# The last quarter of a GLU in two parts of 128 channels, and a norm's sums on VectorE

### What does this kernel compute?

```python
proj = h @ w_in[l]                        # (B, S, 8192)
q_in, f_logit, i_in, o_gate, glu_v, glu_g, gate_a, gate_b = jnp.split(proj, IN_SPLITS, axis=-1)
# mixer A
o = hgrn2_recurrence(q, k, v, g)
o = rms_norm(o, hg_norm_g[l]).reshape(bsz, seq, HG_VWIDTH)
o = (o * jax.nn.silu(o_gate.astype(jnp.float32))).astype(dtype)
y_a = o @ w_hg_out[l]
# mixer B
u = glu_v * jax.nn.sigmoid(glu_g)
u = causal_depthwise_conv(u, conv_w[l], conv_b[l])          # 31 taps
u = jax.nn.silu(layer_norm(u, conv_ln_g[l], conv_ln_b[l]))
y_b = u @ w_conv_out[l]
# merge, and the channel mixer
mixed = jax.nn.sigmoid(gate_a) * y_a + jax.nn.sigmoid(gate_b) * y_b
h = layer_norm(DEEPNORM_ALPHA * h + mixed @ w_out[l], ln1_g[l], ln1_b[l])
ffn_g, ffn_u = jnp.split(h @ w_ffn_in[l], [FFN_HIDDEN], axis=-1)
h = layer_norm(DEEPNORM_ALPHA * h + (jax.nn.silu(ffn_g) * ffn_u) @ w_ffn_out[l], ln2_g[l], ln2_b[l])
```

### Which lines change?

The last quarter's GLU units take two blocks of frames and 128 channels each: the first 16 units make the first 128 channels of all blocks, the next 16 the other 128, in 16 matmuls of 256 columns per unit instead of 8 of 512, and two products on VectorE instead of one. The weight block is packed for that. The sixteen convolution units of quarter 2 run beside the first 24 units, and the first eight of quarter 3, whose channels are complete by then, beside the last 8. Eight convolution units stand alone at the end instead of sixteen, so the thread has 136 units instead of 144, paced evenly over 28 steps. The load of the tap table now runs ahead across the quarters. In the convolution norm, the running sums of tile 2 alone are added on VectorE instead of GpSimd.

```diff
--- before.py
+++ after.py
@@ -34,6 +34,8 @@
 CLEAD = 4
 TAILM = 4
 MA = 0
+QSPLIT = 24
+CW = 1.0
 TAILN = 1
 TBIAS = 0
 NW1 = 12
@@ -677,6 +679,23 @@
                 glu_done[0] = blk + 1
                 return
             ps = newps("c")
+            if q == 3:
+                e, b0 = divmod(blk, NBLK // 2)
+                sg = rot("sg", sg1)
+                for i in range(2):
+                    b = 2 * b0 + i
+                    mmg([(ps[:, i * 256:(i + 1) * 256], xT[:, b // 4, kc, b % 4 * 128:b % 4 * 128 + 128],
+                          W[:, kc, e * 256:(e + 1) * 256], kc == 0, kc == 7) for kc in range(8)])
+                act(sg[:].rearrange("p (a b) -> p a b", a=2), ps.rearrange("p (a b) -> p a b", a=2)[:, :, 128:256],
+                    AF.Tanh, scale=0.5)
+                for i in range(2):
+                    b = 2 * b0 + i
+                    stt(ub[par][:, e * 32:(e + 1) * 32, 1 + b, :], quad(sg[:, i * 128:(i + 1) * 128]), 1.0,
+                        quad(ps[:, i * 256:i * 256 + 128]), ALU.add, ALU.mult, er=[("u", par, "z")] + [("u", par, b)] * e,
+                        wkeys=[("u", par, b, e)] + [("u", par, b)] * (1 - e))
+                relps("c", ps)
+                glu_done[0] = q * NBLK + blk + 1
+                return
             mmg([(ps, xT[:, blk // 4, kc, blk % 4 * 128:blk % 4 * 128 + 128], W[:, kc, :], kc == 0, kc == 7) for kc in range(8)])
             sg = rot("sg", sg1)
             act(sg[:], ps[:, 256:512], AF.Tanh, scale=0.5)
@@ -707,7 +726,7 @@
                         rh = T[:, ti + 128:ti + 158] if tail else T[:, ti:ti + 128]
                         lst.append((o, lh, rh, not tail, bool(tail)))
             mmg(lst, rk=ks(T[:], u[:, g * CG // 4:(g + 1) * CG // 4]) + [("u", q % 2, "z")] +
-                [("u", q % 2, b) for b in range(NBLK)])
+                [("u", q % 2, b) if q < 3 else ("u", 1, b, g // 8) for b in range(NBLK)])
             P.ops[-1]["dur"] = 0.48
             ys = yst[G % 3]
             if NBLK < 32:
@@ -720,22 +739,30 @@
                 dst = bass.AP(ys_h, (G * CG + jj) * S, [[128, n], [4 * S, 4], [1, 128]])
                 dma("sp", dst, ys[r0:r0 + n], f"y{G % 3}_{jj}", wr=[("ys", G, jj)], nbytes=1.0)
             relps("c", ps)
-            if g + 2 < CG:
-                conv_load(q, g + 2)
+            if G + 2 < 4 * CG:
+                conv_load(*divmod(G + 2, CG))
 
         def c_thread():
-            for q in range(5):
-                if q > 0:
-                    conv_load(q - 1, 0)
-                    conv_load(q - 1, 1)
-                for k in range(NBLK if q < 4 else CG):
-                    if q < 4:
-                        glu_unit(q, k)
-                    if q > 0:
-                        for g in range(CG):
-                            if (g + 1) * (NBLK if q < 4 else CG) // CG - 1 == k:
-                                conv_unit(q - 1, g)
+            for q in range(4):
+                if q == 1:
+                    conv_load(0, 0)
+                    conv_load(0, 1)
+                n = 0
+                for k in range(NBLK):
+                    glu_unit(q, k)
+                    if q == 0:
+                        todo = 0
+                    elif q < 3:
+                        todo = (k + 1) * CG // NBLK
+                    else:
+                        todo = min(CG, (k + 1) * CG // QSPLIT) + max(0, (k + 1 - QSPLIT) * 8 // (NBLK - QSPLIT))
+                    while n < todo:
+                        conv_unit(*divmod((q - 1) * CG + n, CG))
+                        n += 1
                     yield
+            for g in range(8, CG):
+                conv_unit(3, g)
+                yield
 
         c8 = lambda a: a.rearrange("p (c t) -> p c t", t=64)
         flat = lambda a: a.rearrange("p a t -> p (a t)")
@@ -896,14 +923,19 @@
             assert ok or not force, b
             if ok:
                 w1q.pop(0)
-                w1chunk(b, k, ((("so", "ln")[k % 2], step_no[0] - 1) if step_no[0] > 1 else ("u", 0, 8)))
+                w1chunk(b, k, ((("so", "ln")[k % 2], step_no[0] - 1) if step_no[0] > 1 else ("u", 0, 7)))
             return ok
 
         def w1_flush(b):
             while any(x[0] == b for x in w1q):
                 w1_next(True)
 
-        NUNIT = 4 * NBLK + CG
+        NUNIT = 4 * NBLK + 8
+
+        def units_at(f):
+            w = 4 + (4 * NBLK - 4 + 8 * CW) * f
+            return min(NUNIT, w, 4 * NBLK + max(0.0, w - 4 * NBLK) / CW)
+
         CEND = NSTEP - CLEAD
         ct = c_thread()
         done = [0]
@@ -989,8 +1021,8 @@
                     sq = rot("scr2", sc)
                     act(sq[:], cpre[:, j, :], AF.Square, bias=cb[:, j:j + 1])
                     if j:
-                        tt_(S1[:], cpre[:, 0, :] if j == 1 else S1[:], cpre[:, j, :], ALU.add, eng="pool")
-                        tt_(S2[:], prev[:] if j == 1 else S2[:], sq[:], ALU.add, eng="pool")
+                        tt_(S1[:], cpre[:, 0, :] if j == 1 else S1[:], cpre[:, j, :], ALU.add, eng="dve" if i == 2 else "pool")
+                        tt_(S2[:], prev[:] if j == 1 else S2[:], sq[:], ALU.add, eng="dve" if i == 2 else "pool")
                     prev = sq
                     yield
                 b1, b2 = scb
@@ -1182,7 +1214,7 @@
                     for _ in range(2 * 8 // NST):
                         if w1q:
                             w1_next()
-            start, target = done[0], min(NUNIT, 4 + (NUNIT - 4) * (s + 1) / CEND)
+            start, target = done[0], units_at((s + 1) / CEND)
             nstage, k = 8.0, 0
             for _ in pair(s):
                 k += 1
@@ -1287,8 +1319,9 @@
     for p in range(4):
         w1.append(blk([sl(w_in, p * 256, 256), sl(w_in, 1024 + p * 256, 256)]))
         w1.append(blk([sl(w_in, 3072 + p * 256, 256), sl(w_in, 2048 + p * 256, 256)]))
-    for q in range(4):
+    for q in range(3):
         w1.append(blk([sl(w_in, 4096 + q * 256, 256), sl(w_in, 5120 + q * 256, 256)]))
+    w1.append(blk([sl(w_in, 4096 + h * 1024 + 768 + e * 128, 128) for e in range(2) for h in range(2)]))
     w2 = []
     for j in range(8):
         w2.append(blk([sl(w_in, 6144 + j * 128, 128), sl(w_in, 7168 + j * 128, 128), sl(w_hg, j * 128, 128),
```

### What did one profiled run look like?

One profiled execution on the slowest core, in us unless ns is written; L12 is line 12 of the kernel. 1 busy time (PEld: TensorE's weight loads), 2 busy tenths in 40 slices (PEclk: granted clock), 3 DMA queues, 4 the chain that ended last, 5 costly groups with the idle time before them and its releaser, 6 DMA issues.

```text
span 2326.9 us, 39871 instructions; the slowest of 8 cores (2319.0 to 2326.9 us)
## 1 busy us (share of the span) xinstructions
PE 2276.8 (98%) x14164; PEld 1128.7 (49%) x14164; DVE 1122.9 (48%) x1829; ACT 961.2 (41%) x1267; POOL 427.0 (18%) x526
## 2 busy tenths in 40 slices
PE   7999999999998999999999999999999999999997
PEld 3555555555555554544444444444444444444543
DVE  4566555565557677335345344443533623621522
ACT  3677777777776674231331230241232223211110
POOL 0111111111110011122320320311411410300212
PEclk9999999999999999999999999999999999999999
DMA  7766997897888569899965764864864773764551
GB/s 230 110 111 129 151 148 139 139 162 140 150 167 201 173 226 295 254 202 224 280 217 150 255 217 143 254 205 158 242 197 157 245 219 139 204 208 146 161 205 68
DMA packets 151442, 431.84 MB, mean 186 GB/s; under 512 B 43584, under 2 KB 76352, under 8 KB 122048
## 3 DMA queue, kind: packets, MB, share of 16 engines
q1 hardware_dynamic: 135664, 379.12, 54.7%
q0 software_dynamic: 15584, 50.17, 15.8%
HBM read 421.22 MB, written 70.05 MB: 211 GB/s over the span
## 4 chain that ended last, share of the span: by engine, by line
PE 90%; DMA 4%; ACT 2%; issue 2%; DVE 2%; SPq 1%; POOL 0%; DVEq 0%; POOLq 0%; ACTq 0%
PE pst L488 89%; DMA sb_cpre<-ys 1%; DMA sb_stg<-xt 1%; DMA sb_W<-w 1%; SPq L574 1%; ACT L515 1%; DMA ys<-sb_y 1%; PE pst L500 1%; ACT sb_F L515 0%; DMA sb_W<-w2b 0%; DVE sb_U L533 0%; DVE sb_q L533 0%; DVE sb_q L524 0%; DVE sb_F L857 0%; ACT sb_rs L515 0%
## 5 line engine op out<-in xcount | busy, mean ns | idle before, releaser
L488 PE MATMUL pst<-sb_hT,sb_W 128*128 128x512 bf16 (+1 forms) x2880 | 610.2, 374 | 0.0
L488 PE MATMUL pst<-sb_xT,sb_W 128*128 128x512 bf16 x2560 | 591.5, 379 | 9.2 <-DVE sb_v L541 3.6
L488 PEld LDWEIGHTS pst<-sb_hT,sb_W 128*128 128x128 bf16 x2880 | 281.8, 98 | 326.1
L515 ACT ACTIVATE sb_q<-pst 128x512 f32<-128x512 f32 x296 | 176.0, 595 | 600.1 <-PE pst L488 589.7
L488 PEld LDWEIGHTS pst<-sb_xT,sb_W 128*128 128x128 bf16 x2560 | 246.0, 98 | 302.6 <-issue 17.0
L488 PE MATMUL pst<-sb_W,sb_xT 128*128 128x256 bf16 (+1 forms) x2048 | 357.6, 327 | 13.1 <-ACT sb_xT L557 6.6
L488 PE MATMUL pst<-sb_W,sb_actb 128*128 128x512 bf16 x1408 | 308.3, 380 | 3.6 <-DVE sb_actb L524 2.3
L524 DVE TENSOR_TENSOR sb_actb<-sb_q,pst 128x512 bf16<-128x512 f32 x176 | 120.6, 687 | 363.8 <-PE pst L488 354.2
L488 PEld LDWEIGHTS pst<-sb_W,sb_xT 128*128 128x128 bf16 x2048 | 196.5, 98 | 137.6 <-issue 21.2
L488 PEld LDWEIGHTS pst<-sb_W,sb_actb 128*128 128x128 bf16 x1408 | 138.0, 98 | 171.5 <-issue 6.9
L533 DVE SCALAR_TENSOR_TENSOR sb_q<-sb_q,pst 128x512 f32<-128x512 f32 x120 | 82.2, 687 | 242.2 <-PE pst L488 210.3
(11 more groups left out here) (106 smaller groups left out, 2013.0 us busy)
## 6 DMA issues: line engine op xcount, KB each, us to landing
sb_W<-w2b SPq DMA_DIRECT2D x202, 1024.0 KB, 7.7
sb_T<-tabb SPq DMA_DIRECT2D x64, 632.0 KB, 7.8
w2b<-w POOLq DMA_DIRECT2D x38, 512.0 KB, 10.5
ys<-sb_y SPq DMA_DIRECT2D x64, 256.0 KB, 8.9
sb_cpre<-ys SPq DMA_DIRECT2D x32, 512.0 KB, 7.7
sb_R<-x SPq DMA_DIRECT2D x8, 2048.0 KB, 11.4
out<-sb_R SPq DMA_DIRECT2D x31, 512.0 KB, 9.4
sb_W<-w2b SPq DMA_DIRECT2D x14, 768.0 KB, 5.3
```

Of the source, the lines that this page charges most:

```text
L488: i = e.matmul(o, lhsT=l, rhs=r, start=s0, stop=s1)
L515: P.add("act", lambda e: e.activation(out=out, in_=in_, func=func, **kw), ks(in_, scale, bias) + list(er), (ks(out) if wkeys is None else ...
```

### How long did it take before?

| | |
|---|---|
| time, median of 3 runs | 2329.2 us (2324.72 to 2329.82) |
| the profiled execution | 2328.88 us |
| its span, slowest core | 2326.9 us |
| TensorE matmul (PE) busy | 2276.8 us (98%) |
| VectorE (DVE) busy | 1122.9 us (48%) |
| ScalarE (ACT) busy | 961.2 us (41%) |
| GpSimd (POOL) busy | 427.0 us (18%) |
| share of PE in the chain that ended last | 90% |
| last GLU product written to `sb_u` starts at | 686.4 us |
| last convolution matmul starts at | 776.6 us |
| PE waits from 680 to 870 us, largest four | `sb_U` 3.8, `sb_v` 3.6, `sb_og` 2.7, `sb_F` 1.7 us |
| PE waits from 990 to 1110 us | `sb_actb` 2.3, `sb_W` 1.3 us |

### What did the forecast say?

TensorE, busy 98% of the span, was taken as the bound, its idle time as what can be won. The terms -5 + 0.5 + 1 - 1 gave -4.5 us: 2324.7 us, range 2318 to 2331.

### Faster or slower?

New time over old: 0.9973, so close to no change.

The changed kernel takes 2321.9 us (median of 20 runs, 2319.52 at the lowest) against 2329.9 us before. The ratio is 0.9973, with a 95% interval of 0.9966 to 0.998: about 6.3 us faster. The ratio leaves disturbed runs out; the medians of all runs do not, so in what follows ratios and spans are compared. The profiled execution has a span of 2318.8 us on its slowest core, and the eight cores lie between 2315.1 and 2318.8 us (before 2319.0 to 2326.9 us).

What follows compares the result with a forecast made beforehand.

Steps and rivals of the forecast that it cites:

- filling work for the waits of the recurrence's last steps: End of the recurrence stage: last GLU unit moves to about step 26.3, so 4.5 to 5.5 us of TensorE idle goes.
- the eight convolution units left behind fill the rest about as thinly as before: End of the recurrence stage: behind the last GLU unit, eight convolution units cover the chain's waits no better than before.
- GLU work is also spread 6% thinner earlier, so that costs under 1 us: Earlier recurrence steps, where almost nothing is idle: thinner GLU filling costs TensorE under 1 us; 0.5 in the sum.
- The price of the form: Last quarter's GLU: 256 matmuls of 512 columns become 512 of 256, costing 0 to 1 us.
- The tile 2 term: Convolution norm of tile 2 beside the first SwiGLU: two additions moved from GpSimd to VectorE win some 1 us.
- TensorE lost 2.3 us there: Tile 2's convolution norm: TensorE's loss while VectorE stood 15.41 us behind GpSimd before its copy of the sum.
- its largest term, -5 us: End of the recurrence stage: TensorE idle time removed by the new pacing, 4.5 to 5.5 us, entered as -5.
- The way to a slower time: VectorE, stopped at the late transfer, delays SwiGLU products 5 us; spread units uncover 3 us of chain: about 2335 us; slower 0.13.

### Why was the prediction right, and where it was not?

The forecast was 2324.7 us, 4.5 us less than 2329.2 us, within 2318 to 2331 us. Measured were 2321.9 us and a ratio of 0.9973: the direction and the range held, the gain was larger than the sum, and the sum's parts were not all what they were taken for.

- **The main cause, as forecast: filling work for the waits of the recurrence's last steps.** TensorE idled 10.5 us from 680 to 780 us before and 2.3 us after (median of eight cores), with the waits for `sb_v`, `sb_og` and `sb_F` of the recurrence's chain shrinking from 3.6, 2.7 and 1.7 us to 0, 0.5 and 0.4 us. That moved work fills them is shown by the later pacing put alone into the kernel before: it too took the idle time of this stretch down, to 4.1 us. Nearly all of the gain is made by then: idle time from 60 to 820 us fell by 6.1 us, and tile 0's mean (the first landmark of the second stage) was copied 6.1 us earlier.
- **The size was off: the step that failed was "the eight convolution units left behind fill the rest about as thinly as before".** 4.5 to 5.5 us of idle time was to go, and 8.2 us went. The forecast had it go by the GLU reaching to some 722 us; it did reach there (last product at 721.0 us), and the stretch up to 740 us gave 5.0 us (6.3 to 1.3 us). But from 740 to 780 us, where no GLU unit is left in either kernel, the idle time fell too, from 4.2 to 1.1 us. With the split kept and the GLU ending earlier again (at 697.6 us, by handing out the last eight units at half the rate) it fell there to 0.6 us, and tile 0's merge, the first work of the second stage, began at 754 us instead of 779 us. The convolution ends earlier (764.9 us, and 751.3 us in that run, against 775.8 us), and merge units can take its place. Whether they do all of it, or fewer units alone also relieve ScalarE and VectorE, stays open: an edit that was to hold the merge back by a step moved its first unit by 7.0 and 0.5 us only.
- **Both parts of the order are needed.** The later pacing without the split took the idle time of that stretch down to 4.1 us, and yet the kernel became 0.16% slower (1.0006 to 1.0026). The sixteen convolution units alone ran one per 6.0 us, though handed out twice as fast (5.8 us before), so the convolution ended at 811.8 us, tile 0's norm came 32 us later, and the idle time came back behind 820 us (5.7 to 10.2 us). There TensorE waited 1.4 to 8.1 us by core for weight blocks, before 0.5 us at most, and the four cores with the most of it ended last. The split with the GLU ending at 697.6 us kept 3.9 of the 6.7 us that the change had won by tile 1's mean. The split form with the old order gave nothing (1.0013, 0.9989 to 1.0036). What the split buys is a short end of the convolution, eight units instead of sixteen; with it the GLU could be spread late and the time fell, without it the time rose. What sets the pace of about 6 us for a unit alone was not isolated.
- **"GLU work is also spread 6% thinner earlier, so that costs under 1 us" held.** From 60 to 680 us the idle time of the whole change rose by 2.4 us (2.4 to 4.8 us), but the spread is not what made most of it. The kernel before with the later pacing alone has the same thinner spread, and it idled 0.4 us more there. With the whole change except tile 2's sums it was 0.9 us more. The rest is one gap near 580 us, which no run explains; the sum had no term for it.
- **The price of the form was right.** 0 to 1 us were allowed, 0.8 us measured: 256 matmuls of 512 columns took 58.8 us, the 512 of 256 columns 59.6 us. The Trainium skill, page "TensorE: Matmul & The Clock Gate", section "Wait — 56ns, not 53.3ns?", gives N ÷ 2.4 GHz + about 2.5 ns from start to start; one extra 2.5 ns for each of the 256 pairs would be 0.6 us, an estimate from the page. The trace agrees with this difference, within the tenths that 0.8 us is good to; the matmuls themselves took 230 and 116 ns each here, more than the 216 and 109 ns that the page's formula would give.
- **The tile 2 term was read from the wrong rows.** "TensorE lost 2.3 us there" rested on GpSimd's sums at 1042 us. They are tile 3's: the changed kernel has them on GpSimd still, and VectorE waits 13.06 us for them (before 15.41 us). Tile 2's sums run near 930 us, where TensorE was busy throughout (0.4 us idle from 900 to 1000 us in both kernels), so moving them could win nothing. With the sums alone put back on GpSimd, neither the stretch from tile 1's mean to tile 2's changed (99.3 us) nor the time (0.9978 against 0.9973, within the intervals). The forecast gain of 1 us was none.
- **Part of the nearness is luck.** The waits gave 3 us more than counted; the gap near 580 us and the missing gain of tile 2 took back 2 to 3 us of that. So the sum of -4.5 us lies closer to the measured -6.3 us than its largest term, -5 us, lies to the 8.2 us that the waits gave.
- **The way to a slower time did not come about.** Neither VectorE's order nor the thinner thread held TensorE up by 5 or 3 us. A slower time was found beside it: with the pacing alone the convolution ended late, and weight blocks for the second stage were waited for.

### What carries over to other kernels?

Where independent units fill the waits of a serial chain, count what is left to fill with at the end of the chain, not only on average: the idle time gathers in the steps that are short of it. When such units have a last stage that runs at its own pace whatever the pacing, shorten that stage first (here by splitting the last quarter so that half of its consumers can start early), and only then spread the heavy units late. And before a wait is put down to a piece of code that is used once per tile, find that tile's own instructions in the trace: a helper's line and a tile name are the same for all of them.

### What did the runs show that was not expected?

- A convolution unit costs TensorE 0.53 us (34.0 us of busy time for 64 units), but alone at the end one takes about 6 us of the clock on the wall, whatever the pacing: 5.8 us before, 6.0 us when handed out twice as fast, and on core 2 6.1 us in the changed kernel and 5.7 us for the eight of the kernel that hands them out at half the rate.
- The list schedule reordered ScalarE's work as well: 114 loads of its tables instead of 132, 23.1 us of its busy time (169.4 to 146.3 us), with no share in the gain that can be seen. The kernel before with the later pacing alone had 112 and was slower than before.
- TensorE stopped once for 2.24 us in the middle of a run of like matmuls, waiting for nothing that the trace shows. It was there on six of the eight cores of the changed kernel, 0.9 to 2.5 us long, and on four with tile 2's sums put back on GpSimd, 0.3 us or longer; before it was 0.3 us at most. Neither the later pacing alone nor the split form with the old order has a gap of over 0.3 us there on any core. The timeline of the changed kernel:

```profile
578.44 0.46 PE L490 MATMUL pst<-sb_Qp,sb_K 128*128 128x64 bf16 x10
...
581.13 0.48 PE L490 MATMUL pst<-sb_Qp,sb_K 128*128 128x64 bf16 x6 [2.24 <-issue]
```

- Beside its gaps TensorE also loses clock. On the slowest core it was idle 3.9 us from 860 to 880 us in the kernel before, and the mean granted clock of that window was 0.91, so part of it ran at 1.2 GHz instead of 2.4 GHz; in the changed kernel the same window has 0.91 as well, behind a window with 3.1 us of idle time.
